# Two-layer mixer and mixture-of-experts network: small waits joined, and part of one expert's weights placed in another tile

### What is the reference?

```python
def hier_moe(x, w_rg, b_rg, w_re, b_re, w_gate, w_up, w_down):
    ...
    g_prob = jax.nn.softmax((xt @ w_rg + b_rg).astype(jnp.float32), axis=-1)
    g_val, g_idx = lax.top_k(g_prob, 1)
    ...
    e_val, e_idx = lax.top_k(e_sel, 2)
    e_w = jax.nn.softmax(e_val, axis=-1)
    ...
    for g in range(N_GROUPS):
        hg = jax.nn.silu(jnp.einsum('td,edf->tef', xt, w_gate[g])) * jnp.einsum('td,edf->tef', xt, w_up[g])
        y = y + jnp.einsum('tef,efd->td', hg * gates[:, g, :, None], w_down[g])

def reference(...):
    for layer in range(DEPTH):
        h = rmsnorm(x, norm_mix[layer])
        ...
        x = x + mix
        x = x + hier_moe(rmsnorm(x, norm_ffn[layer]), ...)
    return rmsnorm(x, final_norm)
```

### Which lines change?

- The gate and up matrices of position 30 are loaded into `hT`, the tile that holds the router's transposed input, once the last token tile's logits are done and before position 2's load. The down matrix of position 30 still goes through the ring.
- The down matrices count on semaphores of their own, and TensorE waits for them ahead of the down product.
- The transposes of the two mixers' inputs use all four pairs of PSUM banks, one for each token tile, and their wait for an evacuation is gone.
- GpSimd reads an expert's token count and takes the branch ahead of the wait for the data, in gathers and scatters.
- The first tile's result pair is loaded in two halves, each with a semaphore; the final additions all stand ahead of the final scalings.
- Small semaphores are merged into shared ones with counts: counts, slots and halves become `routed`; the table, lambda and gate semaphores become `tables_in`, `tables_out` and `gate_act`. The diff's core leaves out those renamed waits.

```diff
+EARLY_P = NE - 2
...
         ov_w = last_w
+        early_w = hT[:, :, :].rearrange("p k s -> p (k s)")
         ov_pair = part(15376, NE).bitcast(I32)
...
 
         def mix_T(t):
 
-            return ps[:, 2 * (t % 2):2 * (t % 2) + 2, :].rearrange("p b (k s) -> p (b k) s", s=P)
+            return ps[:, 2 * t:2 * t + 2, :].rearrange("p b (k s) -> p (b k) s", s=P)
 
 
...
 
-        dmas_of_use = [1] * N_MIX0 + [3] * (NE - 1) + [0] + [3] * KT + [1] * 2 + [3] * (NE - 1) + [0]
+        dmas_of_use = [1] * N_MIX0 + [2] * (NE - 2) + [0, 0] + [3] * KT + [1] * 2 + [2] * (NE - 2) + [0, 0]
 
...
-            return loaded_value(EXPERT_USE[layer] + b) + 48 * i
+            return loaded_value(EXPERT_USE[layer] + b) + 32 * i
+
+        def down_loaded_value(layer, i, b):
+
+            use = EXPERT_USE[layer] + b
+            before = sum(1 for u in range(N_MIX0, N_MIX0 + NE - 1) if u % RING == use % RING) if layer else 0
+            return 16 * (before + 1) + 16 * i
...
             def load(use, dst, src):
                 sp.dma_start(dst, src).then_inc(slot_loaded[use % RING], 16)
 
-            def load_matrices(layer, e, slot, loaded, down_free=None):
+            def load_matrices(layer, e, slot, loaded, down_sem, down_free=None):
+                load_gate_up(layer, e, slot, loaded)
+                if down_free is not None:
+
+                    sp.wait_ge(down_done, down_free)
+                load_down(layer, e, slot, down_sem)
+
+            def load_gate_up(layer, e, slot, loaded):
                 sl = bass.ds(e, 1)
                 sp.dma_start(slot[:, 0:2048], w_gate[layer][sl].rearrange(
                     "o (p k) f -> p (o k f)", k=KT)).then_inc(loaded, 16)
                 sp.dma_start(slot[:, 2048:4096], w_up[layer][sl].rearrange(
                     "o (p k) f -> p (o k f)", k=KT)).then_inc(loaded, 16)
-                if down_free is not None:
-
-                    sp.wait_ge(down_done, down_free)
+
+            def load_down(layer, e, slot, down_sem):
+                sl = bass.ds(e, 1)
                 sp.dma_start(slot[:, 4096:6144].rearrange("p (k n) -> p k n", k=FT), w_down[layer][sl].rearrange(
-                    "o p k n -> p (o k) n")).then_inc(loaded, 16)
+                    "o p k n -> p (o k) n")).then_inc(down_sem, 16)
 
             def load_expert(layer, i, b, down_free=None):
                 s = (EXPERT_USE[layer] + b) % RING
-                load_matrices(layer, expert_at(i, b), ring[:, s, :], slot_loaded[s], down_free)
+                load_matrices(layer, expert_at(i, b), ring[:, s, :], slot_loaded[s], down_loaded[s], down_free)
 
             def load_last_expert(layer):
 
@@ -485,7 +502,7 @@
                     sp.wait_ge(mlstm_merged, H)
                 else:
                     sp.wait_ge(mixer_used, N_MIX0 + KT)
-                load_matrices(layer, NE - 1, last_w, last_loaded)
+                load_matrices(layer, NE - 1, last_w, last_loaded, last_loaded)
...
                             wait_slot_free(sp, EXPERT_USE[layer] + b)
                             if b == 2:
 
+                                sp.wait_ge(logits_done, 4 * (layer + 1))
+                                load_gate_up(layer, expert_at(*divmod(EARLY_P, RING)), early_w, early_loaded)
                                 sp.wait_ge(xg_loaded[0], 16 * (NE // XB) * layer + 16)
                             load_expert(layer, i, b)
                         else:
 
                             before = base + i * RING + b - RING + 1
-                            sp.wait_ge(gu_done, before)
-                            load_expert(layer, i, b, before)
+                            if last and i * RING + b == EARLY_P:
+                                s = (EXPERT_USE[layer] + b) % RING
+                                sp.wait_ge(down_done, before)
+                                load_down(layer, expert_at(i, b), ring[:, s, :], down_loaded[s])
+                            else:
+                                sp.wait_ge(gu_done, before)
+                                load_expert(layer, i, b, before)
                 expert_loop(sp, body)
...
                 src = pair_dram[layer].rearrange("(k t p) d -> t p k d", k=2, p=P)
-                for t in range(TT):
+                sp.dma_start(yp[:, 0, 0, :], src[0][:, 0, :]).then_inc(first_pair, 16)
+                sp.dma_start(yp[:, 0, 1, :], src[0][:, 1, :]).then_inc(yp_loaded[0], 16)
+                for t in range(1, TT):
                     sp.dma_start(yp[:, t, :, :], src[t]).then_inc(yp_loaded[t], 16)
...
             def transpose_first(t):
 
                 pe.wait_ge(xn_ready, t + 1)
-                if t >= 2:
-                    pe.wait_ge(rest_ready, t - 1)
                 src = xn(0, t).rearrange("s (p k) -> s k p", k=KT)
                 for k in range(KT):
-                    mm = pe.transpose(ps[:, 2 * (t % 2) + k // 4, (k % 4) * P:(k % 4 + 1) * P], src[:, k, :],
+                    mm = pe.transpose(ps[:, 2 * t + k // 4, (k % 4) * P:(k % 4 + 1) * P], src[:, k, :],
                                       ident[:, :])
                 mm.then_inc(xT_done, 1)
 
@@ -601,11 +625,9 @@
             def transpose_mix1(t):
 
                 pe.wait_ge(x_ready, TT + t + 1)
-                if t >= 2:
-                    pe.wait_ge(rest_ready, TT + t - 1)
                 src = x_sb[:, t, :].rearrange("s (p k) -> s k p", k=KT)
                 for k in range(KT):
-                    mm = pe.transpose(ps[:, 2 * (t % 2) + k // 4, (k % 4) * P:(k % 4 + 1) * P], src[:, k, :],
+                    mm = pe.transpose(ps[:, 2 * t + k // 4, (k % 4) * P:(k % 4 + 1) * P], src[:, k, :],
                                       ident[:, :])
                 mm.then_inc(xT_done, 1)
...
+                def is_early(i, b):
+                    return isinstance(i, int) and i * RING + b == EARLY_P
+
                 def weights(i, b):
                     return last_w if is_last(i, b) else ring[:, (EXPERT_USE[layer] + b) % RING, :]
...
                     g = base + i * RING + b
                     use = EXPERT_USE[layer] + b
                     count = tokens_of(i, b)
-                    if is_last(i, b):
+                    if is_early(i, b):
+                        pe.wait_ge(early_loaded, 32 * (layer + 1))
+                    elif is_last(i, b):
                         pe.wait_ge(last_loaded, 48 * (layer + 1))
                     else:
                         pe.wait_ge(slot_loaded[use % RING], expert_loaded_value(layer, i, b))
                     pe.wait_ge(xgT_ready, g + 1)
                     if not (first and b < 2 and layer == 0):
                         pe.wait_ge(hidT_ready, g - 1)
-                    sized(count, lambda small: gate_up(weights(i, b), xgT[:, b % 2], 2 + b % 2, small, gu_done))
+                    sized(count, lambda small: gate_up(early_w if is_early(i, b) else weights(i, b), xgT[:, b % 2], 2 + b % 2, small, gu_done))
...
                     g = base + i * RING + b
                     count = tokens_of(i, b)
                     pe.wait_ge(hidT_ready, g + 1)
+                    if not is_last(i, b):
+                        pe.wait_ge(down_loaded[(EXPERT_USE[layer] + b) % RING], down_loaded_value(layer, i, b))
                     if not (first and b < 2 and layer == 0):
                         pe.wait_ge(y_ready, g - 1)
                     sized(count, lambda small: down(weights(i, b), hidT[:, b % 2, :], 4 + 2 * (b % 2), small, down_done))
...
 
             def combine(layer, t):
 
-                dve.wait_ge(yp_loaded[t], 16 * (layer + 1))
                 for k in range(2):
+                    dve.wait_ge(first_pair if t == k == 0 else yp_loaded[t], 16 * (layer + 1))
                     ins = dve.scalar_tensor_tensor(out=x_sb[:, t, :], in0=yp[:, t, k, :],
                                                    scalar=pair_w[:, layer, k, t:t + 1], in1=x_sb[:, t, :],
...
 
 
             dve.wait_ge(g_final_loaded, 16)
-            combine(1, 0)
             for t in range(TT):
-                if t + 1 < TT:
-                    combine(1, t + 1)
+                combine(1, t)
+            for t in range(TT):
                 dve.wait_ge(rstd_ready, 16 + t + 1)
...
                 for b in range(2):
                     pool.wait_ge(xn_stored[b], 32 * (layer + 1))
 
-                def gather_step(i, b):
+                def gather_ahead(i, b):
 
                     e = expert_at(i, b)
+                    turned = base + i * RING + b - XB + 1
                     pool.tensor_copy(tok_now[:, b:b + 1], slot_tok[:, layer, bass.ds(e, 1)]).then_inc(tok_copied, 1)
                     pool.wait_ge(tok_copied, base + i * RING + b + 1 - XB * (layer + 1))
                     pool.sem_inc(indirect_turn, 1)
                     count = tokens_of(layer, e)
                     with pool.If(count > SMALL):
+                        pool.wait_ge(gT_done, turned)
+                        pool.sem_inc(indirect_turn, 1)
```

(66 more changed lines are left out.)

### What did one profiled run look like?

The page is one execution under the profiler, slowest core; times in us unless marked ns, Lnnn a source line. Parts: engine busy times, 40 slices in busy tenths (PEclk is TensorE's granted clock), DMA queues, the critical chain, the costliest instruction groups (busy, mean ns, idle before and its releaser), DMA issues. The chain is left out here.

```text
span 1197.4 us, 17289 instructions
## 1 busy us (share of the span) xinstructions
PE 1028.7 (86%) x5937; PEld 696.7 (58%) x5938; DVE 448.3 (37%) x902; ACT 291.6 (24%) x507; POOL 213.2 (18%) x426
## 2 busy tenths in 40 slices
PE   4999999998968989989883999999959888789860
PEld 2999877965535546655442777775535454446430
DVE  6652577454442222222225544423432212222215
ACT  6323366651011111111113522001021111111111
POOL 2220000021012322322312000000022323222212
PEclk7999999989988998999996999999969999999995
DMA  8132221262019999999967323334059999999815
GB/s 217 52 107 71 71 71 57 86 281 109 32 39 396 403 407 396 409 392 374 412 208 247 85 62 105 141 156 178 35 192 397 399 394 399 401 401 384 348 60 207
DMA packets 93899, 274.77 MB, mean 229 GB/s; under 512 B 19274, under 2 KB 58314, under 8 KB 69260
## 3 DMA queue, kind: packets, MB, share of 16 engines
q1 hardware_dynamic: 79612, 252.19, 55.5%
q0 software_dynamic: 10560, 16.94, 4.1%
q10 hardware_dynamic: 3664, 4.76, 1.1%
HBM read 266.64 MB, written 25.03 MB: 244 GB/s over the span
## 5 line engine op out<-in xcount | busy, mean ns | idle before, releaser
L712 PE MATMUL ps<-ring,work 128*64 128x256 f32 (+1 forms) x1984 | 269.6, 401 | 54.9 <-DMA ring<-in_moe_w_down 41.4
L712 PEld LDWEIGHTS ps<-ring,work 128*64 128x64 f32 (+1 forms) x1984 | 172.6, 150 | 137.7 <-issue 78.1
L839 PE MATMUL ps<-hT_r,ring_r 128*128 128x512 f32 x512 | 165.2, 398 | 4.6 <-DVE work_r L1390 2.6
L1517 DVE TENSOR_TENSOR work<-work,ps 128x256 f32<-128x256 f32 x64 | 27.0, 421 | 330.4 <-ACT work L1115 330.4
L729 PE MATMUL ps<-ring,work 128*64 128x512 f32 (+1 forms) x496 | 131.6, 603 | 0.0
L839 PE MATMUL ps<-ring_r,hT_r 128*128 128x256 f32 x640 | 117.1, 285 | 0.3 <-PE ps L839 0.3
L839 PEld LDWEIGHTS ps<-hT_r,ring_r 128*128 128x128 f32 x512 | 97.0, 189 | 29.5 <-issue 4.8
L1120 ACT ACTIVATE work<-ps 128x1024 f32<-128x1024 f32 x64 | 65.5, 1023 | 172.7 <-PE ps L729 172.7
L1995 POOL DMA_INDIRECT pair_rows<-work,half_now x57 | 57.7, 1013 | 265.8 <-issue 265.8
L839 PEld LDWEIGHTS ps<-ring_r,hT_r 128*128 128x128 f32 x640 | 99.7, 192 | 0.6 <-issue 0.5
L1115 ACT ACTIVATE work<-ps 128x256 f32<-128x256 f32 x64 | 24.5, 383 | 278.9 <-PE ps L712 278.9
(11 more groups left out here) (252 smaller groups left out, 1130.5 us busy)
## 6 DMA issues: line engine op xcount, KB each, us to landing
ring<-in_moe_w_gate SPq DMA_DIRECT2D x62, 1024.0 KB, 13.9
ring<-in_moe_w_up SPq DMA_DIRECT2D x62, 1024.0 KB, 17.3
ring<-in_moe_w_down SPq DMA_DIRECT2D x62, 1024.0 KB, 17.4
ring<-in_ab_w_in SPq DMA_DIRECT2D x14, 1024.0 KB, 7.0
ring<-in_c_w_in SPq DMA_DIRECT2D x24, 512.0 KB, 5.9
work<-pair_rows SPq DMA_DIRECT2D x8, 1024.0 KB, 8.1
x_sb<-in_x SPq DMA_DIRECT2D x8, 512.0 KB, 5.1
ring<-in_ab_w_out SPq DMA_DIRECT2D x2, 2048.0 KB, 7.5
```

The source lines that it names most:

```text
L712: mm = pe.matmul(o.rearrange("s (g f) -> s g f", g=2), xt[:, k, 0:SMALL if small else CAP], rhs, start=(k == 0), stop=(k == KT - 1))
L839: mm = pe.matmul(out, a, b, start=(k == 0 and n == 0), stop=(k == KT - 1 and n == 2))
L1517: dve.tensor_tensor(hid_v.rearrange("p (f c) -> p f c", f=FT), sil_v.rearrange("p (f c) -> p f c", f=FT), ps[:, bank, :].rearrange("p (f g ...
```

### What were the times without the change?

| | us |
|---|---|
| time, median of 3 runs | 1197.94 (1196.47 to 1198.99) |
| the profiled execution's own time | 1199.1 |
| its span in the trace | 1197.4 |
| TensorE busy | 1028.7 (86%) |
| VectorE busy | 448.3 (37%) |
| ScalarE busy | 291.6 (24%) |
| GpSimd busy | 213.2 (18%) |
| HBM traffic over the span | 244 GB/s |

### What happened to the run time?

The kernel now needs 0.76% less time.

| | before | after |
|---|---|---|
| median, us | 1198.24 (1196.18 to 1199.31, 6 runs) | 1188.15 (1187.53 to 1193.78, 6 runs) |
| span of the profile, us | 1197.4 | 1186.0 |
| TensorE busy, us | 1028.7 | 1024.5 |

The ratio is 0.9924, with a 95% interval of 0.9904 to 0.9944: 10.1 us faster by the medians, where 20.5 us had been forecast. The two profiled executions lie 11.4 us apart, 1.3 us more than the medians; what follows on stretches comes from these two.

What follows compares the result with a forecast made beforehand. The weight stream was taken to bound both expert stages, TensorE close behind. Stages 14.5 us, first mixer's transposes 2, scatters 2 and the rest 2 summed to 20.5 us, giving 1177.4 us, range 1170 to 1187 us.

Steps and rivals of the forecast that it cites:

- 5.3 us a layer for the bytes out of the full stream: Expert stages: loading position 30's gate and up early takes 2.1 MB out of the stream, 5.3 us a layer at 399 GB/s.
- the down matrix's own semaphore: End of each expert stage: the gate-up product can start one matrix earlier, 2.6 us, once a stage.
- The stage gains: Both expert stages: early load and separate down semaphore together, 7 us in the first layer and 7.5 us in the second.
- The cap that misled: Expert stages: the 7.9 us a layer is capped by TensorE, whose idle time, 15.7 and 25.6 us, is above that.
- The fear that the early load would hold up the gathers: Stage starts: early load delays both by 5.3 us and small waits give nothing, 1208 us; chance of slower 0.02.
- The small waits: Outside the stages' weight stream: first mixer's transposes, scatters' count and branch, and remaining small changes, 2 us each.
- Transposes of the first mixer in a bank pair of their own: First mixer: the third transpose's 3.27 us wait for an evacuation eases as ScalarE and VectorE run on, 2 us.
- GpSimd's count and branch ahead of the wait: Last scatter of each layer: it starts sooner after its evacuation, 1 us a layer, 2 us in all.
- The rest: Second mixer's transposes, halved first result pair and reordered final additions: 2 us together.

### Why was the prediction wrong?

**The outcome and its main cause.** The kernel became 10.1 us faster (1198.24 to 1188.15 us), half of the 20.5 us forecast and outside the range of 1170 to 1187 us. A position here is the turn of one of the 32 experts in a stage, 0 to 31. The two expert stages are bound by the stream of weights, and the early load (gate and up matrices of position 30, brought in before the stage) took its 2.1 MB off the end of that stream, where nearly nobody waited for them. Position 29's matrices stand ahead of position 30's and did not land sooner for it (its product started at 604.76 us with the early load and at 604.59 us without); TensorE still waited 1.51 us for them (1.18 us in the second stage), and then ran positions 29, 30 and 31 at its own 6.82 us each. With the early load taken out the kernel took 1189.35 us, 1.2 us more, a difference inside the spread of the runs. With the same bytes loaded early for position 28, so that the matrices of 29 and 30 move up, it took 1180.54 us, 7.6 us less. The size of the load was right; its place in the stream decided.

**The step that failed: 5.3 us a layer for the bytes out of the full stream.** The forecast took the bytes removed, divided by the rate of 399 GB/s, for the time by which the stage ends sooner. That holds only if what ends the stage stands behind the removed bytes. Here the end was position 29's landing plus TensorE's work for three positions. The rows to read were the last gate-up products of the stage in the kernel before: the distance from position 29 to 30 was 7.82 us, against 6.82 us from 30 to 31, where the weights had long been in. That 1.0 us (8.18 less 6.82, or 1.4 us, in the second stage) is about what position 30's matrices could give; with the down matrix's own semaphore and no early load the wait ahead of it was 1.55 and 1.11 us. The stage gains, forecast at 7 and 7.5 us for the early load and the down semaphore together, were 3.66 and 3.41 us; the early load's part of them was 0.75 and 0.50 us in place of 5.3.

**The cap that misled.** The forecast checked its 7.9 us a stage (5.3 for the early load, 2.6 for the down matrix's own semaphore) against TensorE's idle time on matrices, 15.7 and 25.6 us, and found room. But that idle time lies all along the stage, and bytes taken off the end of the stream can't touch what lies ahead of them. After the change the idle time on matrices was 15.3 and 26.4 us, nearly the same. With the load for position 28 in its place, ahead of two positions that waited, the idle time ahead of these products fell from 51.8 to 41.0 us in the two stages together.

**The step that held: the down matrix's own semaphore, 2.6 us a stage.** With the wait for the down matrix put back ahead of the gate-up product the kernel took 1192.80 us, 4.7 us more, and position 29 of the first stage started 2.82 us later. The gain comes once for each stage: counted from position 0, position 27 started after 228.6 to 229.4 us in the three kernels with that wait and after 227.0 and 227.1 us in the changed kernel and the one without the early load (second stage: 231.1 to 231.3 against 228.5 and 227.9 us). The Trainium skill (DMA: Bandwidth & Descriptors, Queues, rings and completion order) says that on each DMA engine descriptors are consumed in ring order. The trace agrees in that the wait followed the order of issue: with the wait for the down matrix position 29 started at 607.58 us, with gate and up alone at 604.76 us.

**The fear that the early load would hold up the gathers did not come true.** It ran where the DMA share had been 0.07 and 0.01 (now 0.62 and 0.88), and in the first layer the first gather was issued 6.45 us after the last logits were read with it (346.44 to 352.89 us) and 6.46 us without it (346.98 to 353.44 us); in the second layer both took 6.43 us.

**The small waits, in sum near the forecast, in parts not.** With the early load and the separate down semaphore both undone the kernel took 1193.87 us, 4.6 us under the kernel before (1198.46 us, timed beside it); 6 us had been forecast for the small parts. The split below comes from one trace a kernel; ranges are over the five kernels that have the part.
- Transposes of the first mixer in a bank pair of their own: forecast 2 us, measured 2.14 us at the first product (24.11 to 21.97 us; range 1.93 to 2.20).
- GpSimd's count and branch ahead of the wait: forecast 2 us, measured between a loss of 0.4 us and a gain of 0.8 us. The last scatter did start sooner behind the end of its evacuation, ScalarE's copy of the result out of PSUM: 0.80 us against 1.53 in the first layer, 1.14 against 2.08 in the second, and 0.80 to 0.87 and 1.12 to 1.15 us over all five kernels. But the memset that waits for the scatter to complete came 6.45 us after the evacuation against 5.81, and 5.63 against 5.91, so that in the changed kernel nothing of the 1.7 us won at the issue was left. In the four others it came 5.47 to 6.20 us and 5.39 to 5.58 us after it. In the first layer it was 5.5 us in the two kernels where TensorE waits for the down matrix ahead of the gate-up product and 6.1 to 6.5 us in the three where it doesn't. What the completion waits for was not isolated and stays open.
- The rest (the second mixer's transposes, the first result pair loaded in halves, the order of the final additions): forecast 2 us, measured 2.8 us (2.44 us from the first layer's memset to the second mixer's first product, range 1.50 to 2.44; 0.37 us from the second layer's memset to the last scaling, range 0.05 to 1.14).
- Not in the forecast: from the second mixer's first product to the second stage the changed kernel was 0.70 us slower (0.3 to 0.8 us in all five). The cause was not looked into.

At the very end, all additions ahead of all scalings gave little that these traces can tell. Before, the last root on GpSimd ran while VectorE was idle; after, it ran beside three scalings on VectorE. First the kernel before, then the changed one:

```profile
1186.06 0.54 POOL L1895 TENSOR_TENSOR rstd<-ms,neg_half 128x1 f32<-128x1 f32 x1
1186.63 1.28 DVE L1876 SCALAR_TENSOR_TENSOR work<-x_sb,rstd,work 128x1024 f32<-128x1024 f32 x1 [0.71 <-POOL rstd L1895]
```

```profile
1171.16 3.66 DVE L1904 SCALAR_TENSOR_TENSOR work<-x_sb,rstd,work 128x1024 f32<-128x1024 f32 x3
1172.50 1.17 POOL L1922 TENSOR_SCALAR ms<-ss 128x1 f32<-128x1 f32 x1 [0.87 <-ACT work L1121]
1173.76 1.47 POOL L1923 TENSOR_TENSOR rstd<-ms,neg_half 128x1 f32<-128x1 f32 x1
1175.26 1.29 DVE L1904 SCALAR_TENSOR_TENSOR work<-x_sb,rstd,work 128x1024 f32<-128x1024 f32 x1 [0.44 <-POOL rstd L1923]
```

The root took 1.47 us instead of 0.54, and the operation ahead of it 1.17 us instead of 0.50, on the path to the last scaling. The order of the additions was not tested alone.

### What carries over to other kernels?

When bytes are taken out of a saturated, ordered stream of loads, count the gain at the first consumer behind them, not as bytes over rate: read the last few waits of the stage and how much own work follows them. Take out bytes ahead of the consumers that still wait. Here position 28 in place of 30 made the same early load worth 8.8 us (1189.35 to 1180.54 us) instead of about 1. And total idle time on a stream is not a budget that any saving can draw on: here it was 15.7 and 25.6 us in the two stages before and 15.3 and 26.4 us after, and the 5.3 us a layer expected of the early load came to about 1 us in all.

### What did the runs show of the hardware?

- Small operations on GpSimd took 1.2 to 1.5 us beside VectorE's additions and scalings, and 0.5 us alone (rows above). The Trainium skill (SBUF — State Buffer, Who interferes with whom) says that a VectorE instruction with two SBUF inputs contends with a GpSimd instruction that reads SBUF. Both tensor inputs of the additions and scalings are in SBUF (`x_sb` and `work`), and the trace agrees, with 0.54 against 1.47 us.
- The same router products of the last tile took 1.98 us before and 2.87 us after in layer 0. From 345 to 350 us before the granted clock was 0.97; from 340 to 350 us after it was 0.72, and it was 0.50, the lower of the two levels, from 345 us on. These products stood at 1.98 us again with the early load taken out and with position 28 loaded early, so it does not go with the load. Such swings of 0.5 to 1 us stand in the table of shifts as noise.
